# One direct pair in the second pass of the Up projection, with three activation sums made on GpSimd

## The edit

Pair 17 is no longer direct; the second pass has one direct pair (n = 16), and pair 17 is its first in the seven-product form. S2, S4 and S3 of the second pass (12 subtractions of 128x512 elements) move from VectorE to GpSimd, with a semaphore of their own, and ScalarE and VectorE get a new order of work during pair 16. The first pass stays as it was.

```diff
--- before.py
+++ after.py
@@ -341,6 +341,7 @@
         h_evac_done = sem("h_evac_done")
         h_hi_done = sem("h_hi_done")
         h_sum_done = sem("h_sum_done")
+        h_add_done = sem("h_add_done")
         w_full = [sem(f"w_full{r}") for r in range(4)]
         w_sum_done = sem("w_sum_done")
         w_hi_done = sem("w_hi_done")
@@ -381,12 +382,17 @@
         HX_SLOT = (0, 1, 2, 3, 4, 0, 1, 2), (2, 2, 2, 2, 2, 2, 2, 2)
         HI_SEQ = (0, 1, 7, 3, 4, 2, 5, 6), (0, 1, 3, 7, 4, 2, 5, 6)
         V_NAMES = (("lo0", "lo1", "lo7", "lo3", "S1", "S2", "S4", "S3", "lo4", "lo2", "lo5", "lo6"),
-                   ("S1", "lo0", "lo1", "lo3", "lo7", "S2", "S4", "S3", "lo4", "lo2", "lo5", "lo6"))
+                   ("S1", "lo0", "lo1", "lo3", "lo7", "lo4", "lo2", "lo5", "lo6"))
+        ADDED = ("S2", "S4", "S3")
         V_SEQ = [[(n, b) for n in names for b in range(TB)] for names in V_NAMES]
 
         def h_sum_at(p, name, b):
 
             return len(V_SEQ[0]) * p + V_SEQ[p].index((name, b)) + 1
+
+        def h_add_at(name, b):
+
+            return TB * ADDED.index(name) + b + 1
 
         def h_hi_at(p, k, b):
             return TB * len(HI_SEQ[0]) * p + TB * HI_SEQ[p].index(k) + b + 1
@@ -396,7 +402,11 @@
 
 
         def direct(n):
-            return n % NPAIR < 2
+            return n % NPAIR < (2 if n < NPAIR else 1)
+
+        def first_full(n):
+
+            return not direct(n) and direct(n - 1)
 
         def count(per_direct, per_pair, n, i):
 
@@ -419,7 +429,7 @@
 
         def w_order(n):
 
-            return (0, 1, 2, 3) if direct(n) else (0, 1, 2, 4, 5, 3, 6) if n % NPAIR == 2 else (0, 1, 2, 3, 4, 5, 6)
+            return (0, 1, 2, 3) if direct(n) else (0, 1, 2, 4, 5, 3, 6) if n == 2 else (4, 5, 0, 1, 2, 3, 6) if first_full(n) else (0, 1, 2, 3, 4, 5, 6)
 
         def w_at(n, k):
             return count(4, NK, n, w_order(n).index(k))
@@ -436,15 +446,17 @@
 
             if n % NPAIR == 0:
                 return product_at(n - 1, k)
-            if n % NPAIR == 1:
+            if n == 1:
                 return product_at(n - 2, 4 + k) if k < 3 else product_at(n - 1, 7)
-            if n % NPAIR == 2:
+            if n == NPAIR + 1:
+                return product_at(n - 1, 4 + k) if k < 4 else product_at(n - 2, k)
+            if n == 2:
                 return product_at(n - 2, 4 + k) if k < 3 else product_at(n - 1, (None, None, None, 7, 4, 5, 6)[k])
             return product_at(n - 1, k)
 
         def before_direct(n):
 
-            return n - 1 if not direct(n - 1) else n - 3
+            return next(m for m in (n - 1, n - 2, n - 3) if not direct(m))
 
         def h_source(k, b):
 
@@ -717,7 +729,7 @@
                     sp.wait_ge(h_norm_done, 16)
                     sp.dma_start(grow[:, :], gfin.to_broadcast([P, D])).then_inc(gfin_full, 16)
                     sp.wait_ge(h_hi_done, 2 * TB * len(HI_SEQ[0]))
-                    sp.wait_ge(h_sum_done, 2 * len(V_SEQ[0]))
+                    sp.wait_ge(h_sum_done, len(V_SEQ[0]) + len(V_SEQ[1]))
                     load_step_u(0)
                 if n == 27:
                     load_step_d(0)
@@ -916,6 +928,25 @@
                 mixer_pool(q, False)
             mixer_pool(NQ - 1, True)
 
+            def h_add(name, b):
+
+                v = hraw[:, SLICE[b], :, :]
+                if name == "S2":
+                    pool.wait_ge(h_sum_done, max(h_sum_at(1, "S1", b), h_sum_at(1, "lo7", b)))
+                    pool.tensor_tensor(v[:, A21, :], s2t[:, b, :], v[:, A11, :], ALU.subtract).then_inc(h_add_done, 1)
+                elif name == "S4":
+                    pool.wait_ge(h_add_done, h_add_at("S2", b))
+                    pool.wait_ge(h_sum_done, h_sum_at(1, "lo1", b))
+                    pool.tensor_tensor(v[:, A12, :], v[:, A12, :], v[:, A21, :], ALU.subtract).then_inc(h_add_done, 1)
+                else:
+                    pool.wait_ge(h_add_done, h_add_at("S2", b))
+                    pool.wait_ge(h_sum_done, h_sum_at(1, "lo0", b))
+                    pool.tensor_tensor(v[:, A11, :], v[:, A22, :], v[:, A21, :], ALU.subtract).then_inc(h_add_done, 1)
+
+            for name in ADDED:
+                for b in range(TB):
+                    h_add(name, b)
+
             def inv_rms3(n):
                 c = slice(n % 8, n % 8 + 1)
                 pool.wait_ge(sq3_done, n + 1)
@@ -1094,10 +1125,12 @@
                 for b in range(TB):
                     if k in (0, 1, 3, A21_ROLE):
                         act.wait_ge(h_evac_done, h_evac_at(p, 0 if k < 2 else 1, b))
+                    elif p and k != 4:
+                        act.wait_ge(h_add_done, h_add_at({2: "S2", 5: "S4", 6: "S3"}[k], b))
                     else:
                         act.wait_ge(h_sum_done, h_sum_at(p, {2: "S2", 4: "S1", 5: "S4", 6: "S3"}[k], b))
                     if k == 6:
-                        act.wait_ge(prod_done, product_at(NPAIR * p + 1, 6))
+                        act.wait_ge(prod_done, product_at(NPAIR * p + 1 - p, 6))
                     elif p:
                         act.wait_ge(prod_done, product_at(NPAIR - 1, H_SLOT[k]))
                     elif k in (3, A21_ROLE):
@@ -1303,6 +1336,18 @@
                         relu_22(n - 1)
                         square_22(n - 1)
                         h_high(p, A21_ROLE)
+                        h_high(p, 4)
+                        direct_out(n, 0)
+                        w_high(n + 1, 4)
+                        w_high(n + 1, 5)
+                        h_high(p, 2)
+                        direct_out(n, 1)
+                        w_high(n + 1, 0)
+                        h_high(p, 5)
+                        direct_out(n, 2)
+                        w_high(n + 1, 1)
+                        w_high(n + 1, 2)
+                        continue
                     direct_out(n, 0)
                     for k in range(3):
                         w_high(n + 1, k)
@@ -1888,18 +1933,27 @@
                     if p:
                         combine_end(n - 1)
                         h_low(p, A21_ROLE)
-                        for k in range(3):
-                            w_low(n + 1, k)
-                    else:
-                        for k in range(3):
-                            w_low(n + 1, k)
-                        sums(p, "S1")
+                        h_low(p, 4)
+                        for i in range(3):
+                            w_sum(n + 1, i)
+                        w_low(n + 1, 4)
+                        w_low(n + 1, 5)
+                        h_low(p, 2)
+                        w_low(n + 1, 0)
+                        h_low(p, 5)
+                        w_low(n + 1, 1)
+                        w_sum(n + 1, 3)
+                        w_low(n + 1, 2)
+                        continue
+                    for k in range(3):
+                        w_low(n + 1, k)
+                    sums(p, "S1")
                     sums(p, "S2")
                     sums(p, "S4")
                     sums(p, "S3")
                     h_low(p, 4)
                     continue
-                if n % NPAIR == 1:
+                if n == 1:
                     w_low(n, 3)
                     direct_sums(n - 1)
                     for i in range(3):
@@ -2421,7 +2475,7 @@
 
                 p = n // NPAIR
                 pe.wait_ge(w_lo_done, w_at(n, k))
-                if n % NPAIR == 2 and k in (2, 4, 5, 6):
+                if first_full(n) and k in (2, 4, 5, 6):
                     pe.wait_ge(h_sum_done, h_sum_at(p, f"lo{k}", TB - 1))
                 if k == 0:
                     if direct(n - 2):
```

## The program it belongs to

```python
def mlp_sublayer(x, norm_g, w_up, w_down):      # w_up 1024x4096, w_down 4096x1024
    h = rms_norm(x, norm_g)
    return x + jnp.square(jax.nn.relu(h @ w_up)) @ w_down
```

## The kernel as it stood

| | before |
|---|---|
| time, median of 3 runs (lowest to highest) | 2030.81 us (2030.38 to 2030.96) |
| profiled execution: time, span | 2030.85 us, 2029.0 us |
| TensorE matmuls (PE) busy | 2010.4 us, 99% |
| VectorE (DVE) busy | 1416.0 us, 70% |
| ScalarE (ACT) busy | 889.3 us, 44% |
| GpSimd (POOL) busy | 187.6 us, 9% |
| granted TensorE clock, mean | 0.999 |

### One profiled run, no edit

The page is one execution under the profiler, slowest core; times in us unless marked ns, Lnnn a source line. Parts: engine busy times, 40 slices in busy tenths (PEclk is TensorE's granted clock), DMA queues, the critical chain, the costliest instruction groups (busy, mean ns, idle before and its releaser), DMA issues.

```text
span 2029.0 us, 26899 instructions
## 1 busy us (share of the span) xinstructions
PE 2010.4 (99%) x9980; PEld 1691.8 (83%) x9980; DVE 1416.0 (70%) x2042; ACT 889.3 (44%) x1497; POOL 187.6 (9%) x278
## 2 busy tenths in 40 slices
PE   9999999999999999999999999999999999999998
PEld 7988898889889887888888888887788888888886
DVE  5685578558746967777778767676667668667667
ACT  5433543443354336545446554445333334433333
POOL 1042113203320320000000000000000000000001
PEclk9999999999999999999999999999999999999999
DMA  7133412522251333676856556678956578756572
GB/s 280 54 103 131 145 63 73 193 84 84 94 200 66 103 111 98 146 185 159 181 151 144 141 150 161 168 196 216 380 206 253 204 303 314 295 207 252 205 290 83
DMA packets 101806, 348.64 MB, mean 172 GB/s; under 512 B 10251, under 2 KB 12204, under 8 KB 84268
## 3 DMA queue, kind: packets, MB, share of 16 engines
q1 hardware_dynamic: 99372, 338.53, 52.2%
q10 hardware_dynamic: 2304, 8.39, 1.1%
HBM read 270.21 MB, written 76.68 MB: 171 GB/s over the span
## 4 chain that ended last, share of the span: by engine, by line
PE 93%; DMA 3%; DVE 2%; ACT 1%; issue 1%; SPq 0%; POOLq 0%; ACTq 0%; POOL 0%; DVEq 0%
PE bank L2093 29%; PE bank L2095 28%; PE bank L2094 28%; PE bank L2190 1%; PE bank L2218 1%; DMA d_raw<-in_wdn 1%; PE bank L2266 1%; PE bank L2247 1%; PE bank L2269 1%; DMA wraw<-in_wup 1%; PE bank L2309 1%; PE bank L2233 1%; PE bank L2274 1%; PE bank L2204 1%; DVE hT_lo L1404 1%
## 5 line engine op out<-in xcount | busy, mean ns | idle before, releaser
L2093 PE MATMUL bank<-h_hi,w_lo 128*128 128x512 f32 x912 | 356.0, 390 | 3.2 <-ACT tA L1123 1.8
L2095 PE MATMUL bank<-h_hi,w_hi 128*128 128x512 f32 x912 | 354.9, 389 | 0.0
L2094 PE MATMUL bank<-h_lo,w_hi 128*128 128x512 f32 x912 | 354.9, 389 | 0.0
L2093 PE MATMUL bank<-d_hi,u_lo 128*128 128x512 f32 x896 | 349.0, 390 | 3.3 <-DVE d_lo L1964 3.3
L2094 PE MATMUL bank<-d_lo,u_hi 128*128 128x512 f32 x896 | 348.6, 389 | 0.0
L2095 PE MATMUL bank<-d_hi,u_hi 128*128 128x512 f32 x896 | 348.6, 389 | 0.0
L1272 ACT ACTIVATE u_hi<-u_raw 128x1024 fp32r<-128x1024 f32 x112 | 118.5, 1058 | 332.7 <-PE bank L2095 318.3
L1964 DVE TENSOR_TENSOR u_lo<-u_raw,u_hi 128x1024 fp32r<-128x1024 f32 x112 | 136.9, 1223 | 179.5 <-ACT u_hi L1272 179.5
L2093 PE MATMUL bank<-ring_hi,hT_lo 128*128 128x384 f32 (+1 forms) x672 | 241.3, 359 | 0.0
L2095 PE MATMUL bank<-ring_hi,hT_hi 128*128 128x384 f32 (+1 forms) x672 | 234.1, 348 | 0.0
L2094 PE MATMUL bank<-ring_lo,hT_hi 128*128 128x384 f32 (+1 forms) x672 | 233.8, 348 | 0.0
(11 more groups left out here) (210 smaller groups left out, 3104.9 us busy)
## 6 DMA issues: line engine op xcount, KB each, us to landing
u_raw<-u_dram SPq DMA_DIRECT2D x56, 1024.0 KB, 4.8
d_raw<-in_wdn SPq DMA_DIRECT2D x56, 1024.0 KB, 6.9
stage<-in_wmix SPq DMA_DIRECT2D x108, 512.0 KB, 4.4
u_dram<-ur SPq DMA_DIRECT2D x32, 1280.0 KB, 9.6
wraw<-in_wup SPq DMA_DIRECT2D x128, 256.0 KB, 3.9
e_raw<-in_wdn SPq DMA_DIRECT2D x24, 1024.0 KB, 8.9
xq<-in_x SPq DMA_DIRECT2D x16, 512.0 KB, 3.6
x_dram<-xq ACTq DMA_DIRECT2D x16, 512.0 KB, 3.3
```

Of the source, the lines that this page charges most:

```text
L2093: pe.matmul(dst, al, bh, start=(first and k == 0), stop=False, skip_group_check=chain)
L2094: pe.matmul(dst, ah, bl, start=False, stop=False, skip_group_check=chain)
L2095: last = pe.matmul(dst, ah, bh, start=False, stop=(final and k == n - 1), skip_group_check=chain)
```

## Timing with the edit

New time over old: 1.0036, so close to no change.

The changed kernel takes 2039.04 us (median of 6 runs, 2038.79 to 2041.29), the kernel before 2031.75 us beside it: a ratio of 1.0036 (95% interval 1.0024 to 1.0047), slower by about 7.3 us. Its profiled execution took 2039.21 us with a span of 2037.4 us, 8.4 us longer than the span before.

What follows compares the result with a forecast made beforehand. TensorE was taken to bound the kernel: 2031.75 us is not its base; 2030.81 - 2.72 (one product less) + 0.1 = 2028.2 us, between 2027.3 and 2029.9 us in 8 of 10 cases.

Steps and rivals of the forecast that it cites:

- One product less is worth 2.72 us: Up stage, pair 17: seven products instead of eight take 12 matmuls, 4 x 0.68 = 2.72 us, off TensorE.
- VectorE is relieved of 7.4 us and is no later than before: Before pair 17: VectorE loses 12 sums, 7.4 us, and reaches pair 17's outputs no later than pair 18's before.
- GpSimd needs 1.3 us for each sum: Second pass: at 1.3 us each, GpSimd's twelve sums end near 1118 us; ScalarE wants the last at 1119 us.
- TensorE's wait for tA, a copy that ScalarE makes, comes back in the same size: The 0.6 us wait, in pair 18 before the change, returns in pair 17 at about that size.
- The strongest way to the slower side: GpSimd takes 1.93 us per sum, ScalarE copies pair 17's first result 4 us late: 2033 or 2035 us; slower side 0.07.

## Review

### Why the prediction was wrong

Predicted were 2028.2 us, a gain of 2.6 us; measured were 2039.04 us, a loss of 7.3 us. The main cause: GpSimd's twelve subtractions and VectorE's instructions, which both read two tensors from SBUF, took turns. From 1101.8 to 1122.1 us each instruction of VectorE took about 1.7 us instead of 0.62 us, the low part of pair 17's first weight block was ready at 1125.06 us (1111.9 us with the subtractions cut to 8 of 512 columns), and TensorE, free for pair 17 at 1117.1 us, waited 8.0 us; its clock then fell to half and cost another 2.9 us. Against that stand the 2.7 us of the product that was saved. With the subtractions so cut, and all else as in the change, the kernel took 0.9986 (0.9977 to 0.9995) of the time before.

- **One product less is worth 2.72 us.** Right: with the twelve subtractions cut to 8 columns the kernel took 2.5 us less than the one before, and up to the wait the changed kernel ran at the same times as the one before.
- **VectorE is relieved of 7.4 us and is no later than before.** This is the step that failed. The prediction took the work that moved off VectorE at its price there (12 x 0.62 us) and put nothing on what stayed, as if the two engines worked side by side without touching. The count of VectorE's work was right: with the subtractions cut, it reached pair 17's first combination 9.8 us after the pair's first matmul, as it had for pair 18 before the change. The price of an instruction was not: VectorE got 7.4 us of work less, and the twelve instructions that it ran beside GpSimd got about 1.1 us longer each, 13 us in all. With GpSimd doing twelve subtractions of the same size into a tile that nobody read, VectorE still went to 1.7 us, and the kernel took 2038.61 us. With GpSimd only writing for almost as long, VectorE stayed at 0.62 us, and the kernel took 2028.41 us.
- **GpSimd needs 1.3 us for each sum.** Too low: it was 1.7 us, with the time that GpSimd waited for VectorE in it, and the last ended at 1122.1 us and not near 1118 us. Being late alone does little harm: with GpSimd only writing blocks in place of the sums they came until 1120.8 us, and TensorE waited 0.8 us in the whole stretch.
- **TensorE's wait for tA, a copy that ScalarE makes, comes back in the same size.** Right: 0.5 us, against 0.6 us. The 0.1 us that the sum adds to it has no row behind it, and it changes nothing.
- **The strongest way to the slower side was GpSimd at 1.93 us, with ScalarE held up, 2033 to 2035 us.** The side was right and the way wrong. It let GpSimd be slow and saw the harm in who waits for it; but ScalarE is not shown waiting for a single sum, and its longest wait, 12.0 us, was for VectorE. The harm was in what GpSimd does to an engine that does not wait for it.
- **The clock.** No step of the prediction had it. A wait of TensorE of 8.0 us did not cost 8.0 but 10.9 us.

The trace of the kernel before held the warning. In the mixer GpSimd's operations on 384 to 525 elements ranged from 1.06 to 1.93 us. One and the same group of VectorE, a tensor times a column of factors, took 0.68 us when GpSimd was idle and 3.25 us beside it. An instruction of VectorE that reads two tensors, as in the change, took 0.96 us, and 1.84 us beside two operations of GpSimd that took 3.74 us together. VectorE's timeline of the kernel before, and GpSimd's:

```profile
91.89 3.25 DVE L1460 TENSOR_SCALAR sc<-sc,rinv 128x128 f32<-128x128 f32 x3
...
103.79 0.68 DVE L1460 TENSOR_SCALAR sc<-sc,rinv 128x128 f32<-128x128 f32 x3
...
109.81 0.96 DVE L1487 TENSOR_TENSOR zt<-zt,rt 128x768 f32<-128x768 f32 x1
...
111.67 1.84 DVE L1487 TENSOR_TENSOR zt<-zt,rt 128x768 f32<-128x768 f32 x1
```

```profile
90.43 4.63 POOL L843 TENSOR_TENSOR rt<-zt,tabs 128x384 f32<-128x384 f32 x4 [64.31 <-ACT zt L1008]
...
110.84 3.74 POOL L843 TENSOR_TENSOR rt<-zt,tabs 128x384 f32<-128x384 f32 x2 [15.79 <-DVE zt L1487]
```

A spread of nearly two within one form was read as an uncertainty of GpSimd's price. The rows point to the other engine, on both sides: all eight of the 32 operations of GpSimd's line 843 that took 1.85 us or more ran beside such instructions of VectorE on 768 elements.

The Trainium skill, "SBUF — State Buffer", section "Who interferes with whom", states the rule: a VectorE instruction with two SBUF inputs contends with a GpSimd instruction that reads SBUF, and not with one that only writes it; by the section "Summary: rules for kernel authors" of the same page of the Trainium skill, the second of the two waits until the first has finished. The traces agree: 1.77 us for VectorE beside subtractions, 0.69 us (0.60 us from start to start) beside memsets.

The pace of 1.7 us is also close to the sum of two prices, 1.06 us (the shortest GpSimd operation on 525 elements before the change) and 0.62 us. That is what two queues of instructions that alternate one by one would give; it is an estimate, as no trace has a GpSimd subtraction of 512 elements with VectorE idle. No run varied how many tensors either engine reads.

Would the sums have fitted on VectorE? They do not: there the kernel took 1.0016 (1.0007 to 1.0026) of the time before, since the first combination of pair 17, counted from the pair's first matmul, came 5.5 us later than with the sums cut, and TensorE waited 4.9 us for tA. With the sums on either engine that was tried, one direct pair is too short a lead in this order of work. Whether another order, or an earlier start of the sums, would bring the 2.7 us was not tried.

### What to carry to other kernels

Work moved from VectorE to GpSimd is not free for VectorE: where both read two SBUF tensors at a time, count for the stretch in which they overlap the sum of both prices for each instruction of VectorE, and hold that against the slack of whoever waits for VectorE. In these profiles it did not show as idle time; look for the same form with two durations, and for an engine that is fully busy with few instructions. A wait that appears on a saturated TensorE costs more than its length where the granted clock falls with it, here 10.9 us for a wait of 8.0 us.

### What the runs showed of the hardware

- GpSimd subtractions of 128x512 float32 and VectorE's of the same shape alternate at 1.7 us for a pair of them; memsets of GpSimd (0.53 us for 128x512) leave VectorE at 0.62 us.
- A GpSimd subtraction of 128x8 took 0.20 us when it began between two instructions of VectorE, and 0.58 to 0.68 us otherwise, about as long as one of VectorE's; VectorE stayed at 0.62 us.
- After TensorE had been idle for 8.0 us, the granted clock was 0.50, and the matmuls started 0.43 us apart instead of 0.23 us until 6.1 us after the restart. The page "TensorE: Matmul & The Clock Gate" of the Trainium skill, section "Part 1: The HAM clock gate", has two levels of this clock, 2.4 and 1.2 GHz; the ratio of 0.43 to 0.23, 1.9, is close to that of the levels.
- With the sums on VectorE a wait of TensorE of 2.8 us, 6 us after one of 2.1 us, was followed by a short slow stretch too: the starts of the matmuls were 0.43 us apart from 1134.93 to 1137.91 us.
